# Rope keys of four cache pages turned in one VectorE block transpose, and ScalarE's rounded copy moved ahead of the squares

### What is the reference?

```python
def mla_keys(c, p):
    k_nope = jnp.einsum('bsc,chd->bshd', c, mla_up(p)[..., :QK_NOPE])
    return rms_norm(k_nope, p['mla_kn_nope_g'])

def mla_scores(q_nope, q_pe, k_nope, k_pe):
    s = jnp.einsum('bqhd,bkhd->bhqk', q_nope, k_nope).astype(F32) \
        + jnp.einsum('bqhr,bkr->bhqk', q_pe, k_pe).astype(F32)
    return s * MLA_SCALE

def page_step(carry, phys):
    c_blk = ckv_pool[phys]
    kp_blk = kpe_pool[phys]
    s = mla_scores(q_nope, q_pe, mla_keys(c_blk, p), kp_blk)
    return update(carry, s, c_blk), None
```

### What does the change do?

- A page's rope keys are loaded to 32 partitions, four tokens' rows side by side in each, so that four pages fill 128 partitions (`kpage` is now one block of 128x256 for four pages).
- VectorE transposes such a block in 32x32 squares (`turn_rope`, once in four pages). The result holds, for each of two halves k of the 64 rope numbers, 32 rope numbers of four pages on 128 partitions.
- The rope scores of four pages are two matmuls with 16 columns that accumulate in PSUM, against a block-diagonal arrangement of the rope queries, which GpSimd builds for each sample. They are issued once in four pages.
- TensorE's rope transpose and ScalarE's copy of it (`take_rope`) are gone.
- ScalarE's rounded copy of page g+2 (`take_high`) stands ahead of the squares of page g. It waits for the products of page g itself.

```diff
@@ -238,7 +238,7 @@
     snew9 = keep[:, 608:644].rearrange("p (b h) -> p b h", h=H)
     snew = snew9[:, 1:NB + 1, :]
     osm = keep[:, 644:653]
-    qpair = keep[:, 660:724].rearrange("p (b a h) -> p b a h", b=NB, a=2)
+    qparts = keep[:, 660:724].rearrange("p (b a h) -> p b a h", b=NB, a=2)
     qgain = keep[:, 96:128]
     cnew = keep[:, 128:384]
     convs = keep[:, 384:480].rearrange("p (c b) -> p c b", b=NB)
@@ -1139,8 +1139,9 @@
 
     A_C = 10500
     cpage = [at(A_C + (1 - r) * 8192, PAGES, KL) for r in range(2)]
-    kpage = [at(A_C + 16384 + r * 2048, PAGES, RO) for r in range(2)]
     GROUP = 4
+    BLOCK = P // GROUP
+    kpage = [at(A_C + 16384 + r * 2048, PAGES // GROUP, GROUP * RO) for r in range(2)]
 
     c_in = [[nc.alloc_semaphore(name=f"pages_in_{r}_{g}") for g in range(PAGES // GROUP)] for r in range(2)]
 
@@ -1153,7 +1154,8 @@
                 phys = sp.value_load(table[0:1, bass.ds(i * (2 * PAGES) + (r * PAGES + n), 1)], min_val=0,
                                      max_val=io["cache_mla_ckv"].shape[1] - 1)
                 sp.dma_start(cpage[r][:, n, :], io["cache_mla_ckv"][0, bass.ds(phys, 1), :, :].rearrange("a p c -> (a p) c")).then_inc(c_in[r][g], 16)
-                sp.dma_start(kpage[r][:, n, :], io["cache_mla_kpe"][0, bass.ds(phys, 1), :, :].rearrange("a p c -> (a p) c")).then_inc(c_in[r][g], 16)
+                sp.dma_start(kpage[r][(n - g * GROUP) * BLOCK:(n - g * GROUP + 1) * BLOCK, g, :].rearrange("p (q c) -> p q c", q=GROUP),
+                             io["cache_mla_kpe"][0, bass.ds(phys, 1), :, :].rearrange("a (q p) c -> p (a q) c", q=GROUP)).then_inc(c_in[r][g], 16)
 
 
     A_DT = 6144
@@ -1183,7 +1185,7 @@
     AT_PRODUCTS, AT_SUMS = (5, 6), 7
 
     A_L = A_C + 20480
-    kturn = [at(A_L + n * 128, 128) for n in range(2)]
+    kturn = at(A_L, 2, P)
     square = [at(A_L + 256 + n * 512, 512) for n in range(2)]
     nope = [at(A_L + 1280 + n * 128, PAGES, H) for n in range(2)]
     quads = at(A_L + 1536, KL)
@@ -1191,7 +1193,8 @@
     score = at(A_L + 1924, PAGES + 1, H)
     ssq = [at(A_L + 2056 + n * 128, PAGES, H) for n in range(2)]
     pmax = at(A_L + 2312, 12)
-    qpcur = [at(A_L + 2324 + n * 8, 2 * H) for n in range(2)]
+    qpcur = [at(43176 + n * 2 * GROUP * H, 2, GROUP * H) for n in range(2)]
+    block_of = at(43176 + 4 * GROUP * H, GROUP)
     A_R = A_L + 2340
     turned = [rounded(f"turned{n}", A_R + n * 512, 512) for n in range(2)]
 
@@ -1236,7 +1239,7 @@
     usq, uss, u0, us, ut, nal, uw = (at(17600 + 32 * n, NB * H) for n in range(7))
     h_u, h_len, h_ln, h_root, h_turned, h_copied = (sem(f"reflection_{x}") for x in ("vectors", "lengths", "log", "root", "turned", "weights_copied"))
     k_mask, k_row, k_taken, k_mul, k_raw, k_high = (sem(f"first_keys_{x}") for x in ("row_masked", "row", "row_taken", "scaled", "turned", "high"))
-    p_w, pair_in = sem("pairs_cleared"), sem("pair_in")
+    parts_in = sem("rope_queries_in")
 
     class LateFeatures:
         @staticmethod
@@ -1250,10 +1253,10 @@
                 sp.dma_start(io["s_conv"][0, b, TAPS - 2, :].rearrange("(c p) -> p c", p=P), qkvs[:, :, b],
                              allow_slow_non_contiguous=True).then_inc(f_out, 16)
             load_pages(sp, 0, 0, GROUPS_C[:1])
-            sp.wait_ge(p_w, 1)
-            sp.dma_start(qpair[0:RO, :, 0, :], qps).then_inc(pair_in, 16)
-            sp.dma_start(qpair[RO:P, :, 1, :], qps).then_inc(pair_in, 16)
-            sp.wait_ge(pair_in, 32)
+            for m in range(GROUP):
+                for k in range(2):
+                    sp.dma_start(qparts[m * BLOCK:(m + 1) * BLOCK, :, k, :], qps[k * BLOCK:(k + 1) * BLOCK, :, :]).then_inc(parts_in, 16)
+            sp.wait_ge(parts_in, 16 * 2 * GROUP)
             sp.wait_ge(f_out, 16 * (TAPS + NB))
 
         @staticmethod
@@ -1380,7 +1383,6 @@
             st = late_chain[0]
             if n == 0:
                 st = late_chain[0] = Steps(dve, f_gst)
-                nc.vector.memset(qpair, 0.0).then_inc(p_w, 1)
                 nc.vector.tensor_tensor(usq, qgain, qgain, ALU.mult).then_inc(h_u, 1)
                 nc.vector.memset(al9[:], 0.0)
                 nc.vector.memset(qz9[:], 0.0)
@@ -1490,7 +1492,8 @@
 
         eng.wait_ge(loop_ready, 1)
     p_t, p_h, p_e, p_kt, p_k, p_q, p_r, p_cur = (sem(f"page_{x}") for x in (
-        "turned", "high", "taken", "rope_keys_taken", "keys", "squared", "summed", "queries"))
+        "turned", "high", "taken", "rope_keys_turned", "keys", "squared", "summed", "queries"))
+    p_kr = sem("page_rope_keys_read")
     w_mask, w_row, w_rowt, w_mul, w_rawd, w_highd, w_ready = (sem(f"keys_{x}") for x in (
         "row_masked", "row", "row_taken", "scaled", "turned", "high", "ready"))
     b_al, b_rs, b_mx, b_all, b_nb, b_exp, b_pv, b_qd, b_la, b_lat = (sem(f"soft_{x}") for x in (
@@ -1536,7 +1539,6 @@
                 nc.tensor.transpose(bank[0][:, P:2 * P], cpage[r][:, n, P:2 * P], ident).then_inc(p_t, 1)
                 if taken is not None:
                     pe.wait_ge(p_e, taken)
-                nc.tensor.transpose(bank[1][:, 2 * P:3 * P], kpage[r][:, n:n + 2, :].rearrange("p n w -> p (n w)"), ident)
                 nc.tensor.transpose(bank[1][:, 0:P], cpage[r][:, n + 1, 0:P], ident)
                 nc.tensor.transpose(bank[1][:, P:2 * P], cpage[r][:, n + 1, P:2 * P], ident).then_inc(p_t, 1)
 
@@ -1552,13 +1554,16 @@
                     pe.wait_ge(c_in[r][n // GROUP], loads)
                 turn_pages(r, n, g)
 
-            def rope_scores(i, r, n):
-
-                pe.wait_ge(p_kt, i * PAGES + (r * (PAGES // 2) + n // 2 + 1))
-                if n == 0:
-                    pe.wait_ge(p_cur, 2 * i + (r + 1))
-                    pe.wait_ge(w_rowt, 2 * i + (r + 1))
-                nc.tensor.matmul(bank[4 + r][:, n * H:(n + 2) * H], kturn[n // 2 % 2], qpcur[r], start=True, stop=True)
+            def rope_scores(b, r, g):
+
+                pe.wait_ge(p_kt, b * (PAGES // GROUP) + g + 1)
+                if g == 0:
+                    pe.wait_ge(p_cur, b + 1)
+                    pe.wait_ge(w_rowt, b + 1)
+                out = bank[4 + r][:, g * GROUP * H:(g + 1) * GROUP * H]
+                for k in range(2):
+                    last = nc.tensor.matmul(out, kturn[:, k, :], qpcur[r][:, k, :], start=(k == 0), stop=(k == 1))
+                last.then_inc(p_kr, 1)
 
             def page_products(i, r, n):
                 g = i * (2 * PAGES) + (r * PAGES + n)
@@ -1688,7 +1693,8 @@
                     for p in range(PAGES // 2):
                         n = 2 * p
                         page_products(i, r, n)
-                        rope_scores(i, r, n)
+                        if n % GROUP == 2:
+                            rope_scores(b, r, n // GROUP)
                         turn_next(i, r, n + 2)
                         for part in (n - SLOT_PV, n - SLOT_PV + 1):
                             if b and 0 <= part < PV_PARTS:
@@ -1739,14 +1745,11 @@
                     act.wait_ge(sem("gdn_ln"), c + 1)
                     nc.scalar.activation(osm[:, 4:6], osm[:, 2:4], ACT.Exp, scale=-0.5).then_inc(g_rs, 1)
 
-            def take_rope(g, p):
-
-                act.wait_ge(p_t, g + 2)
-                nc.scalar.activation(kturn[p % 2], bank[1][:, 2 * P:3 * P], ACT.Copy).then_inc(p_kt, 1)
-
             def take_high(g, n):
 
                 act.wait_ge(p_t, g + 1)
+                if g >= 2:
+                    act.wait_ge(p_k, g - 1)
                 nc.scalar.activation(turned[n % 2][:, 0:KL], bank[n % 2][:, 0:KL], ACT.Copy).then_inc(p_h, 1)
 
             def squares(i, r, n):
@@ -1768,17 +1771,14 @@
 
             act.sem_inc(p_q, CREDIT)
             take_high(0, 0)
-            take_rope(0, 0)
             take_high(1, 1)
             for i in range(NB // 2):
                 for r in range(2):
                     b = 2 * i + r
                     for n in range(PAGES):
                         g = i * (2 * PAGES) + (r * PAGES + n)
+                        take_high(g + 2, n)
                         squares(i, r, n)
-                        take_high(g + 2, n)
-                        if n % 2 == 0:
-                            take_rope(g + 2, n // 2 + 1)
                         gdn(n, b)
                         next_keys(n, r, b)
                         if b:
@@ -1865,7 +1865,11 @@
 
 
                     pool.wait_ge(g_ks, b + 1)
-                    nc.gpsimd.tensor_copy(qpcur[r], qpair[:, bass.ds(b, 1), :, :].rearrange("p a b h -> p (a b h)")).then_inc(p_cur, 1)
+                    constant_wait(pool)
+                    for k in range(2):
+                        last = nc.gpsimd.tensor_tensor(qpcur[r][:, k, :].rearrange("p (n h) -> p n h", h=H), row(qparts[:, b, k, :], P, GROUP, H),
+                                                       col(block_of, P, GROUP, H), ALU.mult)
+                    last.then_inc(p_cur, 1)
                     nc.gpsimd.tensor_copy(cb, cv[:, :, bass.ds(b * CH, CH)]).then_inc(g_cb, 1)
```

(11 more changed lines are left out.)

### What does the profiler show before the change?

How to read it: one execution, slowest core, us unless ns; L and a number is a source line. 1 busy time by engine, 2 the same in 40 slices (tenths; PEclk the granted TensorE clock), 3 DMA queues, 4 the chain that set the end, 5 groups by cost and what they waited for, 6 DMA issues and landing times. The chain is left out here.

```text
span 1551.0 us, 28944 instructions
## 1 busy us (share of the span) xinstructions
PE 1459.8 (94%) x10382; PEld 1227.7 (79%) x10382; DVE 837.6 (54%) x1678; ACT 629.6 (41%) x1655; POOL 168.1 (11%) x227
## 2 busy tenths in 40 slices
PE   5999989899999999999999949998879999999998
PEld 5898954787777777777787728776559999999998
DVE  6486866566656565656565633667772333224221
ACT  5245435455555555555555521333233422223211
POOL 0000001021202020202020202243000000000000
PEclk9999969999999999999999968999899999999999
DMA  7122198233222232313131042336143233231331
GB/s 248 27 73 67 46 8 19 75 98 86 77 61 81 57 84 55 86 52 86 52 87 51 1 153 72 110 135 243 56 110 82 81 102 87 81 108 53 94 106 46
DMA packets 207649, 127.91 MB, mean 82 GB/s; under 512 B 66301, under 2 KB 193142, under 8 KB 207518
## 3 DMA queue, kind: packets, MB, share of 16 engines
q1 hardware_dynamic: 207526, 126.38, 32.5%
HBM read 120.05 MB, written 6.37 MB: 82 GB/s over the span
## 5 line engine op out<-in xcount | busy, mean ns | idle before, releaser
L1572 PE MATMUL bank<-keys_high,turned 128*128 128x512 f32 x1024 | 355.9, 408 | 1.4 <-DVE turned L1986 1.4
L1757 ACT ACTIVATE arena<-bank 128x512 f32<-128x512 f32 x256 | 153.3, 599 | 254.5 <-PE bank L1572 254.3
L1572 PEld LDWEIGHTS bank<-keys_high,turned 128*128 128x128 f32 x1024 | 192.6, 188 | 53.0 <-issue 4.1
L1986 DVE TENSOR_TENSOR turned<-bank,turned 128x256 fp32r<-128x256 f32 x258 | 109.2, 424 | 217.4 <-ACT turned L1750 217.0
L1572 PE MATMUL bank<-keys_low,turned 128*128 128x512 f32 x512 | 201.9, 394 | 0.0
L1992 DVE TENSOR_REDUCE arena<-arena 128x4 f32<-128x512 f32 x256 | 173.0, 676 | 0.0
L2821 PE MATMUL bank<-h_high,ffn_high 128*128 128x260 f32 x704 | 142.5, 284 | 3.0 <-DVE h_low L2897 3.0
L2821 PE MATMUL bank<-h_low,ffn_high 128*128 128x260 f32 x704 | 142.8, 284 | 0.0
L2821 PE MATMUL bank<-h_high,ffn_low 128*128 128x260 f32 x704 | 142.1, 284 | 0.0
L2821 PEld LDWEIGHTS bank<-h_high,ffn_high 128*128 128x128 f32 x704 | 109.4, 190 | 3.1 <-issue 3.1
L1572 PEld LDWEIGHTS bank<-keys_low,turned 128*128 128x128 f32 x512 | 96.6, 189 | 16.9
(11 more groups left out here) (545 smaller groups left out, 2999.9 us busy)
## 6 DMA issues: line engine op xcount, KB each, us to landing
arena<-in_cache_mla_ckv SPq DMA_DIRECT2D x256, 128.0 KB, 2.0
arena<-in_ffn_w_gate SPq DMA_DIRECT2D x22, 512.0 KB, 4.1
arena<-in_ffn_w_up SPq DMA_DIRECT2D x22, 512.0 KB, 5.3
arena<-in_ffn_w_down SPq DMA_DIRECT2D x16, 704.0 KB, 4.8
arena<-in_w_in SPq DMA_DIRECT2D x16, 512.0 KB, 4.0
arena<-in_cache_mla_kpe SPq DMA_DIRECT2D x256, 32.0 KB, 1.8
arena<-in_x_prompt SPq DMA_DIRECT2D x8, 512.0 KB, 7.0
arena<-in_w_mix_out SPq DMA_DIRECT2D x2, 2048.0 KB, 11.8
```

The source lines that it names most:

```text
L1572: last = nc.tensor.matmul(bank[2 + n % 2][:], t[:, (2 * part + k) * P:(2 * part + k + 1) * P], w[wpart][:, k, :], start=(m == 0), stop=(m ...
L1757: nc.scalar.activation(square[n % 2], keys[:], ACT.Square)
L1986: nc.vector.tensor_tensor(t[:, KL:2 * KL], bank[n % 2][:, 0:KL], t[:, 0:KL].bitcast(F32), ALU.subtract).then_inc(p_e, 1)
```

### How long did it take before?

| | before |
|---|---|
| time, median of 3 (lowest to highest) | 1552.14 us (1550.53 to 1552.78) |
| the profiled execution: its time / its span | 1552.77 us / 1551.0 us |
| TensorE matmul busy | 1459.8 us (94%) |
| TensorE weight load busy | 1227.7 us (79%) |
| VectorE busy | 837.6 us (54%) |
| ScalarE busy | 629.6 us (41%) |
| GpSimd busy | 168.1 us (11%) |
| DMA, share of 16 engines (main queue) | 32.5% |

### What happened to the run time?

Run time went down by 1.1%.

| | before | after |
|---|---|---|
| median of 4 runs (lowest to highest) | 1552.46 us (1550.53 to 1554.33) | 1536.16 us (1532.18 to 1537.85) |
| ratio of after to before, 95% interval | | 0.9891 [0.9868, 0.9915] |
| the profiled execution: time / span | 1552.77 / 1551.0 us | 1537.85 / 1536.0 us |
| page loop, start of the first key product to start of the last | 282.0 to 890.4: 608.4 us | 283.8 to 877.4: 593.6 us |
| TensorE matmuls and weight loads, each | 10382 | 10253 |

The median fell by 16.3 us. Of the 15.0 us between the two spans the page loop has 14.8.

What follows compares the result with a forecast made beforehand. The prediction took TensorE to bound the page loop. Removed rope-key transposes (14 us) and a shorter wait for VectorE (3 us) made 17 us less, 1535 us, range 1528 to 1545.

Steps and rivals of the forecast that it cites:

- TensorE is the bound, so its queue is what counts: Page loop: TensorE busy 149.02 of 150 us, so time its queue loses or gains per pair of pages counts.
- VectorE's block transposes: Added on VectorE: 64 transposes of 128x256, some 0.5 us each, 32 us in all, off the path.
- About 14 us for the transposes at 0.11 us each: TensorE's queue in the page loop: removing 128 rope-key transposes, 0.11 us apart, saves about 14 us.
- The rope products cost the same in batches, within 2 us: TensorE's rope products, 16 columns instead of 8: about the same cost, within 2 us either way over 64 blocks.
- 3 us for the wait in front of the removed transpose: TensorE's 3.3 us wait for VectorE before the rope transpose: ScalarE's earlier rounded copy saves 3 us.
- The way to the other side: ScalarE's squares and VectorE's sums: product banks released 0.3 us late at 128 pairs, 38 us, about 1573 us; slower 0.05.

### Why was the prediction right?

The main cause: TensorE bounds the page loop, and the change takes one 128x128 transpose out of its queue in each of 128 pairs of pages. Put back alone into the changed kernel, with its result unread, these transposes made the time 1547.37 us instead of 1536.16, and the loop 605.4 us instead of 593.6. The second part, ScalarE's rounded copy ahead of its squares, keeps that gain from turning into a wait: without it, the changed kernel took 1545.81 us. That 17 us were forecast and 16.3 came is in part luck: single terms were off by some 2 to 6 us, in opposite directions.

- **TensorE is the bound, so its queue is what counts.** Right. TensorE was busy for 149.02 of 150 us at a granted clock of 1.00, and VectorE's 10 us more and ScalarE's 6 us less in such a stretch do not show in the sum: the kernel after with the transposes put back had a loop of 605.4 us, the kernel before with only ScalarE's new order 604.7. VectorE's block transposes, forecast at 0.5 us each and off the path, took 0.435 us, and no engine is shown waiting for one.
- **About 14 us for the transposes at 0.11 us each.** Right: the distances behind the spare transposes put back sum to 14.7 us, of which 11.8 show in the loop (10.6 against a second profile of the changed kernel, whose loop was 594.8 us). What an instruction takes from a full queue is the distance to its successor's start, 0.11 us, not its duration of 0.273 us. The Trainium skill, in "TensorE: Matmul & The Clock Gate", Part 4, gives about 275 ns for a 128x128 transpose in bf16 inside one kernel: the trace's 273 ns, in FP32, agrees as a duration; taken as a price for 129 of them, that page's figure would make an estimate of 35 us.
- **The rope products cost the same in batches, within 2 us.** Just missed: from the rope products to the second transpose the distances sum to 36.8 us before and 39.5 after, 2.7 us more. Four passes of 16 columns in a row hold the queue for 0.36 us, two passes of 8 columns twice for 0.28.
- **3 us for the wait in front of the removed transpose.** This is the term that was mis-sized, for a reason that the prediction did not see. In the kernel before the order alone gave 3.7 us of loop. With the rope transpose gone it gave 9.2: without it 602.8 us, with it 593.6 (594.8 in the second profile). The rope products stood between the key products and the transposes in every pair, 0.14 us of work under which VectorE's remainder could come in. In batches they stand there in every second pair only. With the squares first, all 64 pairs without them had the third transpose late, and 57 of the 64 with them had not; with the rounded copy moved ahead of the small copy alone, which starts it 0.05 us sooner, 8 of 64, and the loop fell to 598.0 us. This is 5.8 of the 9.2 us. Another 2.7 us is a wait in one pair of 7 samples, where ScalarE's squares and rounded copy stand behind four exponentials of the softmax; it, too, ends only when the rounded copy comes first.
- **How the sum came out all the same.** The other terms lean the other way: rope products 2.7 us, key products 2.3 us more between their starts, and the transposes gave 11.8 us of loop rather than 14. So 17 us were forecast and 16.3 measured (14.8 of them in the loop), with the two shares differently split: the removal alone, under the old order, gives 5.6 us of loop, and the rest needs the order.
- **The way to the other side**, 38 us for late product banks, did not come. ScalarE does wait for the next page's transposes now, as the waits of ScalarE in the kernel after show, 290 to 870 us (columns: us in total, times, longest):

```profile
ACT turned L1753 <- PE bank L1577: 183.3, 118, 2.5
ACT turned L1753 <- PE bank L1539: 84.1, 117, 1.0
```

  84.1 us in 117 waits for the transposes, all of it in ScalarE's idle time; among TensorE's waits there is none for a square.
- **A small new wait** that the prediction did not have. Early in each sample but the first VectorE waits for GpSimd's maximum over the sample before, and the remainder of a later page stands behind it. Timeline of the kernel after:

```profile
590.73 0.17 DVE L1898 TENSOR_SCALAR arena<-arena 128x4 f32<-128x4 f32 x1 [1.12 <-POOL arena L1794]
590.80 0.42 DVE L1990 TENSOR_TENSOR turned<-bank,turned 128x256 fp32r<-128x256 f32 x1
...
591.27 0.19 PEld L1577 LDWEIGHTS bank<-keys_high,turned 128*128 128x128 f32 x1 [0.23 <-DVE turned L1990]
```

  Weight loads of key products wait so 7 times, 3.5 us in all between 290 and 870 us; in the kernel before it was once, 0.2 us. It comes with ScalarE's order: the kernel before with that order alone has 7 such waits, 5.7 us, and the changed kernel with the squares first has 2, 0.9 us. It is the likely source of the 2.3 us between key products; why the order makes GpSimd's maximum come later for VectorE was not followed up.

### What carries over to other kernels?

Where one engine's queue is full, price an instruction by the distance between its neighbours' starts, and work of another engine by the chain that it lengthens, not by its busy time. Before taking short work out of a full queue, look for what waits in its shadow: here the removal alone gave 5.6 us, and 14.8 with the chain behind it shortened: the rounded copy no longer starts 0.55 us behind the square. The same holds on ScalarE, where a copy of 0.17 us ahead of another delays it by 0.05 us. Distances between starts, split by what stands ahead, show a wait that no "idle before" shows.

### What did the runs show that was not expected?

- A wait in front of one transpose also cost the one behind it: with the squares first, the distance from the third transpose to the fourth was 0.16 to 0.17 us in the pairs without rope products instead of 0.11, and the sum of those distances 18.3 instead of 14.6 us. In one such pair the third transpose's weight load started together with its matmul, at 717.02 us; that of the undisturbed second one had started 0.11 us ahead of its matmul, at 716.75. Behind the longer waits that come once a sample (0.3 to 0.6 us at the third transpose) that distance was 0.16 to 0.17 us too.
- The rope products cost more in batches: 0.36 us for four passes of 16 columns in a row, 0.14 us for two of 8. No run tells the columns from the order.
- Outside the page loop the spans of kernels that are alike there differ by some us: the loop's last product lies 657.2 to 661.8 us ahead of the end in these profiles. For parts worth 4 us the loop is therefore read from the traces.
